# Own keys of dilation 16 counted in the masks of the dilation-4 attention units

**Profiler page.** One profiled execution on the slowest core, in us unless ns is written; L12 is line 12 of the kernel. 1 busy time (PEld: TensorE's weight loads), 2 busy tenths in 40 slices (PEclk: granted clock), 3 DMA queues, 4 the chain that ended last, 5 costly groups with the idle time before them and its releaser, 6 DMA issues.

```text
span 2090.5 us, 36379 instructions; the slowest of 8 cores (2069.6 to 2090.5 us)
## 1 busy us (share of the span) xinstructions
PE 1961.7 (94%) x13820; PEld 1196.6 (57%) x13820; DVE 888.1 (42%) x1332; ACT 507.8 (24%) x952; POOL 343.1 (16%) x341
## 2 busy tenths in 40 slices
PE   5979999999799999988899999999999999999997
PEld 2444444444346454557766666666666666666666
DVE  5166265256568331346544232333323242423236
ACT  3213320235533100459711201011010102010114
POOL 0000241103414110118566100000000000000000
PEclk9989999999899999999999999999999999999999
DMA  8987556865755987519666756445361717272404
GB/s 230 214 210 240 168 146 125 143 131 129 147 114 91 164 127 144 113 53 250 184 133 152 118 85 95 68 78 84 50 110 28 108 30 121 41 122 41 81 21 164
DMA packets 102984, 253.60 MB, mean 121 GB/s; under 512 B 41904, under 2 KB 49984, under 8 KB 94864
## 3 DMA queue, kind: packets, MB, share of 16 engines
q0 software_dynamic: 29040, 136.39, 41.5%
q1 hardware_dynamic: 73488, 114.84, 17.5%
q10 hardware_dynamic: 288, 0.05, 0.0%
HBM read 349.01 MB, written 38.63 MB: 185 GB/s over the span
## 4 chain that ended last, share of the span: by engine, by line
PE 73%; DMA 8%; DVE 7%; ACT 4%; issue 4%; POOL 2%; SPq 2%; DVEq 0%; ACTq 0%; POOLq 0%
PE ps L1053 22%; PE ps L1077 22%; PE ps L626 9%; PE ps L634 8%; PE ps L1017 5%; PE ps L963 3%; DMA Wt_n<-wflat 2%; DMA xc_n<-xo 2%; DMA v_own<-koutx_k 1%; DVE lan_p L1565 1%; DVE prod_t L1463 1%; DVE s_c L1467 1%; POOL rBp_p L1403 1%; DMA vscr<-vt_p 1%; DVE qst_t L1532 1%
## 5 line engine op out<-in xcount | busy, mean ns | idle before, releaser
L1077 PE MATMUL ps<-HT_m,wd_m 128*128 128x348 bf16 (+3 forms) x3072 | 453.7, 310 | 0.3 <-ACT HT_m L1359 0.3
L1053 PE MATMUL ps<-A_n,wu_m 128*128 128x348 bf16 (+1 forms) x3072 | 452.9, 310 | 0.0
L1053 PEld LDWEIGHTS ps<-A_n,wu_m 128*128 128x128 bf16 x3072 | 300.2, 98 | 151.2
L1077 PEld LDWEIGHTS ps<-HT_m,wd_m 128*128 128x128 bf16 x3072 | 299.9, 98 | 151.6 <-issue 0.6
L626 PE MATMUL ps<-A_n,Wt_n 128*128 128x348 bf16 (+4 forms) x1536 | 276.6, 340 | 26.6 <-ACT koutx_k L1190 9.5
L1765 DVE TENSOR_TENSOR x1T_o<-x1T_o,ps 128x348 f32<-128x348 f32 (+3 forms) x384 | 196.1, 515 | 238.0 <-PE ps L1077 238.0
L1359 ACT ACTIVATE HT_m<-rl_o 128x348 bf16<-128x348 f32 (+1 forms) x192 | 94.2, 492 | 744.1 <-DVE rl_o L1745 744.1
L1745 DVE SCALAR_TENSOR_TENSOR rl_o<-ps,rBo_n 128x348 f32<-128x348 f32 (+1 forms) x192 | 99.4, 519 | 350.3 <-PE ps L1053 344.3
L626 PEld LDWEIGHTS ps<-A_n,Wt_n 128*128 128x128 bf16 x1536 | 152.1, 101 | 136.4 <-issue 37.1
L634 PE MATMUL ps<-Wt_n,A_n 128*128 128x512 bf16 x912 | 206.6, 385 | 7.9 <-DMA Wt_n<-wflat 4.4
L634 PEld LDWEIGHTS ps<-Wt_n,A_n 128*128 128x128 bf16 x912 | 88.6, 99 | 113.6 <-issue 15.4
(11 more groups left out here) (319 smaller groups left out, 1916.0 us busy)
## 6 DMA issues: line engine op xcount, KB each, us to landing
wu_m<-wu_flat POOLq DMA_DIRECT2D x16, 2048.0 KB, 17.6
wd_m<-w_down POOLq DMA_DIRECT2D x16, 2048.0 KB, 27.6
Wt_n<-wflat POOLq DMA_DIRECT2D x26, 1024.0 KB, 16.9
xc_n<-xT SPq DMA_DIRECT2D x28, 512.0 KB, 5.5
xs_x<-xT SPq DMA_DIRECT2D x17, 512.0 KB, 9.3
xt_x<-xr POOLq DMA_DIRECT2D x11, 768.0 KB, 13.5
xres_o<-xo SPq DMA_DIRECT2D x16, 520.0 KB, 5.9
wo_o<-wo_flat POOLq DMA_DIRECT2D x8, 1024.0 KB, 10.9
```

Of the source, the lines that this page charges most:

```text
L1053: ins = e.o.matmul(ps[:, 0:n], lhsT=ub[:, kc, fc * 128:(fc + 1) * 128], rhs=A[:, kc, c0:c0 + n], start=kc == 0, stop=kc == 15)
L1077: ins = e.o.matmul(ps[:, 0:n], lhsT=wd[g % 2][:, fc, dc * 128:(dc + 1) * 128], rhs=HT[g % 2][:, fc, c0:c0 + n], start=f8 == 0, stop=f8 == 7)
```

**Old kernel.**

| | us |
|---|---|
| median of 3 runs | 2083.98 |
| lowest, highest | 2082.39, 2087.24 |
| the profiled execution | 2092.16 |
| its span (slowest core, 3) | 2090.5 |
| shortest span of a core (0) | 2069.6 |
| busy, core 3: PE | 1961.7 (94%) |
| DVE | 888.1 (42%) |
| ACT | 507.8 (24%) |
| POOL | 343.1 (16%) |

**Task.**

```python
DILATED_CONFIGS = ((128, 1), (512, 4), (2048, 16))

def strided_window_attention_prompt(q, k, v, dil, slopes):
    # each query t attends to t - j*dil, j = 0..SUB_WINDOW (t - j*dil >= 0)
    ...
    s = jnp.einsum('bnqhe,bnkhe->bnhqk', qb, kb) * (E ** -0.5)
    bias = -slopes[:, None, None] * (dil * dist).astype(jnp.float32)[None]
    s = jnp.where(valid[None, :, None], s + bias[None, None], -jnp.inf)
    lse = jax.nn.logsumexp(s, axis=-1)
    p = jnp.exp(s - lse[..., None])
    o = jnp.einsum('bnhqk,bnkhe->bnqhe', p.astype(v.dtype), vb)

outs, lses = [], []
for _, dil in DILATED_CONFIGS:
    o, lse = strided_window_attention_prompt(aq, ak, av, dil, slopes)
    outs.append(o)
    lses.append(lse)
att_o = combine_dilations(outs, lses)   # softmax over the lses as weights
```

**Change tried.** An own key of dilation 16 lies at a multiple of 16 behind its query, so it is also one of the keys that a dilation-4 unit scores. The change leaves out the two own units of dilation 16 and adds their weights into the mask of the dilation-4 units wherever the distance fits; that mask is now 512 columns wide instead of 256 used twice. A head has ten units instead of twelve, the values are loaded in four orders instead of five (37 tiles instead of 45), and the mask table has 832 columns a head instead of 704. The larger table reaches into the weight region, so it is loaded later, after that region is released, ahead of the first head's values. The first two blocks of output weights are loaded at the start and in the middle of the last head. Reciprocal and quotient of the first half of a head come at unit 1 of the next head instead of unit 0.

```diff
--- before.py
+++ after.py
@@ -52,17 +52,17 @@
     local = [dict(di=0, b=b) for b in range(4)]
     strided = [dict(di=1, r=r, hf=r // 2) for r in range(4)]
     coarse = [dict(di=2, hf=hf) for hf in range(2)]
-    own = [dict(di=3, hf=hf) for hf in range(2)]
-    return strided[0:2] + coarse[0:1] + own[0:1] + local + strided[2:4] + coarse[1:2] + own[1:2]
+
+    return strided[0:2] + coarse[0:1] + local + strided[2:4] + coarse[1:2]
 
 
 ABANKS = attn_banks()
 NB = len(ABANKS)
-FIRST_OF_HALF = {0: 0, 4: 1}
+FIRST_OF_HALF = {0: 0, 3: 1}
 LAG = 5
 NPT = 10
-NVG = 45
-AMW = 704
+NVG = 37
+AMW = 832
 FIN_POOL = (9, 11, 14)
 
 
@@ -548,7 +548,10 @@
     xt.append(Arena(nc, SF_START, "y").alloc("xt2", [128, 24, 128], BF16))
 
 
-    Y1 = Arena(nc, W_START, "a")
+    Y4 = Arena(nc, XC_START, "a")
+    amask = Y4.alloc("amask", [128, 8 * AMW], BF16)
+    valid = Y4.alloc("valid", [128, 256], BF16)
+    Y1 = Arena(nc, Y4.off, "a")
     vg = [Y1.alloc("vg0", [128, NVG, 128], BF16)]
     aq = Y1.alloc("aq", [128, 1024], BF16, 2)
     assert Y1.off <= W_START + 16384
@@ -563,10 +566,6 @@
     rec = Y3.alloc("rec", [128, 1024], F32)
     vg.append(Y3.alloc("vg2", [128, NVG, 128], BF16))
     assert Y3.off <= G_START - 6144
-    Y4 = Arena(nc, XC_START, "a")
-    amask = Y4.alloc("amask", [128, 8 * AMW], BF16)
-    valid = Y4.alloc("valid", [128, 256], BF16)
-    assert Y4.off <= W_START
     ssatt = rBo
 
 
@@ -748,16 +747,11 @@
             r, qv = b["r"], q[:, b["r"] * 256:b["r"] * 256 + 256].rearrange("p (a g j) -> p a g j", a=4, g=2)
             for c0, kt0, g in ((0, 1536, 0), (128, 2048, 0), (256, 2048, 1), (384, 2560, 1)):
                 ins = e.o.matmul(ps[:, c0:c0 + 128].rearrange("p (a j) -> p a j", a=4), lhsT=k[:, kt0 + r:kt0 + r + 509:4], rhs=qv[:, :, g, :], start=True, stop=True)
-        elif b["di"] == 2:
+        else:
             for n in range(8):
                 res = 2 * b["hf"] + n // 4 + 4 * (n % 4)
                 c0 = 512 * b["hf"] + n * 64
                 ins = e.o.matmul(ps[:, n * 64:(n + 1) * 64], lhsT=k[:, res:res + 2033:16], rhs=q[:, c0:c0 + 64], start=True, stop=True)
-        else:
-            qv = q[:].rearrange("p (r c b j) -> p r b c j", r=4, c=2, b=2)
-            for n in range(4):
-                r, bb = 2 * b["hf"] + n // 2, n % 2
-                ins = e.o.matmul(ps[:, n * 128:(n + 1) * 128].rearrange("p (c j) -> p c j", c=2), lhsT=k[:, 2048 + r + 4 * bb:3072:8], rhs=qv[:, r, bb], start=True, stop=True)
         ins.then_inc(*S["full"].hit("aS", h, i))
 
     def pe_values(e, h, i):
@@ -773,7 +767,7 @@
             Pv = P[:].rearrange("p (g s j) -> p s g j", g=4, s=16)
             for hf in range(2):
                 N, D = (PS.f32(x, h, hf)[:, :].rearrange("p (s b g j) -> p s b g j", s=8, b=4, g=2)[:, :, bb] for x in ("aN", "aD"))
-                sl, first = slice(8 * hf, 8 * hf + 8), (i, hf) == (4, 1)
+                sl, first = slice(8 * hf, 8 * hf + 8), (i, hf) == (3, 1)
                 e.o.matmul(N, lhsT=v[:, 2 * bb + 1, :], rhs=Pv[:, sl, 1:3, :], start=first, stop=False)
                 e.o.matmul(N[:, :, 0, :], lhsT=v[:, 2 * bb, :], rhs=Pv[:, sl, 0, :], start=False, stop=False)
                 e.o.matmul(N[:, :, 1, :], lhsT=v[:, 2 * bb + 2, :], rhs=Pv[:, sl, 3, :], start=False, stop=bb == 3 and hf == 0)
@@ -795,20 +789,12 @@
             e.o.matmul(D, lhsT=onesb[:], rhs=Pv[:, :, 1:3, :], start=first, stop=False)
             e.o.matmul(D[:, :, 0, :], lhsT=valid[:, 0:128], rhs=Pv[:, :, 0, :], start=False, stop=False)
             ins = e.o.matmul(D[:, :, 1, :], lhsT=onesb[:], rhs=Pv[:, :, 3, :], start=False, stop=False)
-        elif b["di"] == 2:
+        else:
             hf = b["hf"]
             for n in range(8):
                 res = 2 * hf + n // 4 + 4 * (n % 4)
-                e.o.matmul(PS.f32("aN", h, hf)[:, n * 64:(n + 1) * 64], lhsT=v[:, 21 + res, :], rhs=P[:, n * 64:(n + 1) * 64], start=False, stop=False)
-            ins = e.o.matmul(PS.f32("aD", h, hf)[:, :], lhsT=valid[:, 128:256], rhs=P[:], start=False, stop=False)
-        else:
-            hf = b["hf"]
-            N, D = (PS.f32(x, h, hf)[:, :].rearrange("p (r c b j) -> p r b c j", r=2, c=2, b=2) for x in ("aN", "aD"))
-            Pv = P[:].rearrange("p (r b c j) -> p r b c j", r=2, b=2, c=2)
-            for n in range(4):
-                e.o.matmul(N[:, n // 2, n % 2], lhsT=v[:, 37 + 2 * hf + n // 2 + 4 * (n % 2), :], rhs=Pv[:, n // 2, n % 2], start=False, stop=n == 3 and hf == 1)
-            for rr in range(2):
-                ins = e.o.matmul(D[:, rr], lhsT=onesb[:], rhs=Pv[:, rr], start=False, stop=rr == 1 and hf == 1)
+                e.o.matmul(PS.f32("aN", h, hf)[:, n * 64:(n + 1) * 64], lhsT=v[:, 21 + res, :], rhs=P[:, n * 64:(n + 1) * 64], start=False, stop=n == 7 and hf == 1)
+            ins = e.o.matmul(PS.f32("aD", h, hf)[:, :], lhsT=valid[:, 128:256], rhs=P[:], start=False, stop=hf == 1)
         ins.then_inc(*S["full"].hit("aO", h, i))
 
     def pe_att_ssq(e):
@@ -1319,7 +1305,7 @@
             if u < 8 * NB:
                 h, i = u // NB, u % NB
                 act_exp(e, h, i)
-                if h and i in (0, 4):
+                if h and i in (1, 4):
                     act_recip(e, h - 1, i // 4)
                 if h and i == 6:
                     act_square(e, h - 1)
@@ -1424,7 +1410,7 @@
         e.wait_ge(*S["et"].at(h, i))
         if u >= NPT:
             e.wait_ge(*S["full"].at("aO", (u - NPT) // NB, (u - NPT) % NB))
-        m0, reps, w = ((0, 2, 256), (256, 2, 256), (512, 8, 64), (576, 4, 128))[b["di"]]
+        m0, reps, w = ((0, 2, 256), (256, 1, 512), (768, 8, 64))[b["di"]]
         m0 += h * AMW
         exps = et[u // 2 % 4] if i % 2 else PS.f32("aS", h, i)
         e.o.tensor_mul(out=ptl[u % NPT][:].rearrange("p (a b) -> p a b", a=reps), in0=exps[:, :].rearrange("p (a b) -> p a b", a=reps),
@@ -1689,11 +1675,11 @@
                 h, i = u // NB, u % NB
                 if i % 2 == 0:
                     attn_mask(e, h, i, "ptd")
-                if h and i in (0, 4):
+                if h and i in (1, 4):
                     dve_quot(e, h - 1, i // 4)
                 if h and i == 6:
                     att_row(e, h - 1)
-                if h >= 2 and i == 10:
+                if h >= 2 and i == 8:
                     dve_ssatt(e, h - 1)
 
     def attn_scale(e, h):
@@ -1909,8 +1895,8 @@
             u, = k
             if u == 0:
                 e.wait_ge(*S["d_c2"].at("last"))
-            if u in (3 * NB, 5 * NB):
-                pool_wo(e, u // (2 * NB) - 1)
+            if u in (7 * NB, 7 * NB + 5):
+                pool_wo(e, u % 2)
             if u < 8 * NB:
                 h, i = u // NB, u % NB
                 if i % 2:
@@ -1999,7 +1985,6 @@
         for j in range(3):
             e.o.dma_start(out=v[:, 9 + 4 * j:13 + 4 * j, :], in_=s[1536 + 512 * j:2048 + 512 * j, :].rearrange("(p r) n -> p r n", r=4)).then_inc(*sem.hit(h))
         e.o.dma_start(out=v[:, 21:37, :], in_=s[0:2048, :].rearrange("(p r) n -> p r n", r=16)).then_inc(*sem.hit(h))
-        e.o.dma_start(out=v[:, 37:45, :], in_=s[2048:3072, :].rearrange("(p r) n -> p r n", r=8)).then_inc(*sem.hit(h))
 
     def sp_s0(e, h):
         if h >= 2:
@@ -2091,11 +2076,11 @@
             e.wait_ge(*S["d_kT"].at(1))
             for h in (6, 7):
                 e.wait_ge(*S[f"d_q{h % 2}"].at(h))
-            for dst, src in ((amask, amask_d), (valid, valid_d)):
-                e.o.dma_start(out=dst[:], in_=src).then_inc(*S["d_c2"].hit("last"))
             e.o.dma_start(out=akT[0][:], in_=kscr[0]).then_inc(*S["d_ak0"].hit(0))
         elif kind == "go" and k == (2, 0, 0):
             e.wait_ge(*S["full"].at("wrel", 12))
+            for dst, src in ((amask, amask_d), (valid, valid_d)):
+                e.o.dma_start(out=dst[:], in_=src).then_inc(*S["d_c2"].hit("last"))
             sp_values(e, 0)
             sp_keys(e, 0)
         elif kind == "samp":
@@ -2190,11 +2175,13 @@
         n = np.arange(128)[None, :]
         q1 = 16 * (n % 8) + 4 * (n // 8 % 4) + n // 32
         q4 = 4 * (n % 32) + n // 32
-        for di, (D, q) in enumerate(((1, q1), (4, q4))):
-            am[:, h, di * 256:di * 256 + 128] = weights(h, D, 128 + q - kk)
-            am[:, h, di * 256 + 128:di * 256 + 256] = weights(h, D, q - kk)
-        am[:, h, 512:576] = weights(h, 16, 128 + n[:, 0:64] - kk)
-        am[:, h, 576:704] = np.where(kk % 2 == n // 64, weights(h, 16, n % 64 - kk // 2), 0.0)
+        am[:, h, 0:128] = weights(h, 1, 128 + q1 - kk)
+        am[:, h, 128:256] = weights(h, 1, q1 - kk)
+        am[:, h, 256:384] = weights(h, 4, 128 + q4 - kk)
+        for j, back in ((384, 0), (512, 128), (640, 0)):
+            d = back + q4 - kk
+            am[:, h, j:j + 128] = weights(h, 4, d) + np.where(d % 4 == 0, weights(h, 16, d // 4), 0.0)
+        am[:, h, 768:832] = weights(h, 16, 128 + n[:, 0:64] - kk)
     c["amask"] = am.reshape(128, -1).astype(bf)
     m = np.arange(128)
```

**Estimate beforehand.** No engine was taken to fill the attention stage, ACT being tightest in its densest stretch; 101 steps of 0.99 us become 85 of some 1.04 us, 12 us less: 2084 - 12 = 2072 us, range 2066 to 2078.

**After the run.** Run time stayed within half a per cent, down by 0.48%.

The kernel after took 0.9952 of the time before, 95% interval 0.9929 to 0.9975, so about 10 us less (5 to 15) from 2085.6 us. A second set of rounds gave 0.9943, 0.9928 to 0.9957, 11.9 us less. The prediction was 12 us less, 2072 us, in a range of 2066 to 2078. On the 2084 us it started from, the two ratios give 2074 and 2072 us. The profiled execution took 2073.15 us, with a span of 2071.6 us on its slowest core, 5. The ratios compare executions in which both dies had the same granted clock; two of the first four of the kernel after had a lower one on one die and took 2181 and 2384 us.

What follows compares the result with a forecast made beforehand.

Steps and rivals of the forecast that it cites:

- the late loads: Two output-weight loads moved to the last head; each lands in 10.6 us, with some 15 and 10 steps available: no wait.
- a step (a unit): Attention stage: 101 steps of 0.99 us become 85 of some 1.04 us, 88.4 us in all, 12 us less.
- The work that comes once a head: Attention stage: reciprocals and squares, about 3.5 us of ACT a head, stay and fall on ten units, lengthening each.
- if ScalarE alone set it: Attention stage: were ACT alone the limit, the gain would be 9.4 us.
- TensorE's term: Attention stage: PE loses 64 score matmuls (7.2 us), 64 with values (6.7) and 32 sums (6.5): 20.4 us.
- ScalarE's term: Attention stage: ACT loses 16 exponentials at 0.59 us, 9.4 us.
- GpSimd's: Attention stage: POOL loses eight mask products at a mean of 1.34 us, 10.7 us.
- VectorE's: Attention stage: DVE loses eight mask products at a mean of 0.69 us, 5.5 us.
- the gain reaches the end: Output projection and MLP behind attention are nearly all TensorE in a row, so the 12 us reach the whole time.
- the late mask table: Wider mask table, loaded later while the DMA engines are almost idle; should land long before the attention stage.
- The way to a slower kernel: Shorter heads turn the saving into key waits; late output weights delay the projection some 8 us: about 2086 us; slower, 0.02.

**Why the time came out near the forecast, and by which cause.**

**The main cause, which the prediction had only by half.** The attention stage (a core's first score matmul to its first matmul of the output projection) shrank from 100.5 to 86.6 us (mean of the cores), by two parts of about equal weight. Leaving out two of twelve units a head, with their value load, gave 7.3 us alone (stage 93.2 us), and moving the first two output-weight loads to the last head gave 6.9 us alone (stage 93.6 us). With either in place, the other gave 7.0 or 6.6 us more. In whole time, the kernel before with the loads moved alone took 0.9974 of its time (0.9962 to 0.9986), and with both 0.9952 and 0.9943 in two measurements.

**The step that failed: the loads were judged only where they were moved to.** The prediction asked whether the late loads would be waited for, and found rightly that they would not. It never asked what these 2 MB had cost where they were. In the middle of the stage they ran beside the keys and values of the next head. On one core a head's keys landed 16.8 us after their issue, where that core's other keys took 5.5 to 8.9 us, and TensorE stood for 8.2 us. On all cores SyncE was also held for 6.1 to 11.5 us at the issue of the value loads behind the second output-weight load (1.5 to 2.0 us with the loads moved), so that the next keys were issued late. The waits for keys were 5.3 us a core and vanished when the loads alone were moved. The prediction had read this wait on one core, the slowest, where it was 1.5 us, and took it as a risk for the new kernel; on the other seven cores it was 1.6 to 10.3 us. On the prediction's core TensorE stood for 6.4 us more in stops for which the trace names nothing, against 1.3 us with the loads moved; waits for keys and such stops together cost every core 6.6 to 10.5 us before and at most 3.5 us with the loads moved. A third part goes with the clock. Where TensorE had stood for 8.2 us its granted clock fell to 0.50, the lower of its two levels (1.2 GHz). Of the 6.9 us that the move alone gave, 4.9 were idle time of TensorE and 2.0 its busy time for the same matmuls, at a mean granted clock of 0.96 instead of 0.93. The Trainium skill says under DMA: Bandwidth & Descriptors, "Issuing engines are not separate DMA queues", that transfers issued by different engines run on the same 16 DMA engines and interleave. This trace agrees: keys that SyncE had issued took 16.8 us to land when a 1 MB load issued by GpSimd followed 1.1 us behind them.

**The term that was mis-sized: what the units are worth.** The prediction took a step (a unit) as 0.99 us and let it grow to 1.04 us, for 12 us of gain from 16 steps. Both numbers had the waits in them that came with the loads, on the core that was read 1.5 us for keys and 6.4 us of the unexplained stops. With the loads out of the way, a step of the twelve-unit kernel takes 93.6 / 101 = 0.93 us and one of the ten-unit kernel 86.6 / 85 = 1.02 us, so the steps grew by 10%, not 5%, and the units gave 7 us, not 12. The two errors, of 5 us too much for the units and 7 us too little for the loads, nearly cancelled, and that is why the total fell in the range.

**Why the steps grew.** The work that comes once a head (two reciprocals, two quotients, a square) now falls on ten steps, as forecast. Another part was not forecast: the first value matmuls of a head must wait until VectorE has read the accumulators of the head before. Counted in steps the distance shrank from five to four, for the first half of a head because its quotient now comes at unit 1, for the second because its first unit now is unit 3 instead of 4; and this wait grew from 0.2 to 7.2 us a core. With the quotients of seven heads cut to a 32nd the stage fell from 86.6 to 83.3 us and the wait to 2.0 us. VectorE had 7.5 us less to do in that run, so at most 3.3 us are due to the wait.

**Which engine sets the stage: none alone.** The prediction gave 9.4 us as the gain if ScalarE alone set it. Taking 5.4 us from ScalarE in the twelve-unit kernel with late loads shortened the stage by 2.4 us; taking 2.9 us of busy time from TensorE shortened it by 0.5 us, about the difference between two executions of one kernel. ScalarE counts for a little under half of what it loses, TensorE for hardly anything. The rest passes through the chain of scores, exponential, mask and values; which link of it holds each step was not told apart.

**TensorE's term was twice too large.** The sum of the groups of matmuls gave 20.4 us; its busy time in the stage fell by 9.1 us from 80.9 (twelve units, early loads) to 71.7 us (ten units, same loads). A group's busy time counts the last matmul of each run of two or four with its full duration, though the next group's matmuls start within it, as these rows of the kernel before show (core 3: start, duration):

```profile
989.04 0.39 PE L746 MATMUL ps<-aq_a,akT_g 128*128 128x128 bf16 x4
989.26 0.39 PE L809 MATMUL ps<-ptlx_b,vg_a 128*128 128x128 bf16 x4
989.48 0.38 PE L811 MATMUL ps<-ptlx_b,onesb_c 128*128 128x256 bf16 x2
989.70 0.39 PE L746 MATMUL ps<-aq_a,akT_g 128*128 128x128 bf16 x4
```

Each run shows 0.38 or 0.39 us, and the next starts 0.22 us behind it. The 9.1 us over 160 matmuls, of 128 columns and one in five of 256, are 57 ns each. In a run of twelve units with late loads that left out 80 of them, 64 of 128 columns and 16 of 256, they were 37 ns each, so the saving depends on what stands beside them. The Trainium skill, TensorE: Matmul & The Clock Gate, in "Step-by-step: what each phase is for", says the drain of one matmul overlaps the next and gives 55.6 ns for 128 columns back to back; the trace agrees where matmuls stand back to back: 0.22 us for four of 128 columns are 55 ns each. The error cost nothing here, since TensorE's work does not set the stage. ScalarE's term (9.4 us forecast, 9.1 measured), GpSimd's (10.7 and 9.1) and VectorE's (5.5 and 5.9) were right or near.

**That the gain reaches the end** held: the stretch from the output projection on took 1050 to 1054 us in every one of these kernels, and nothing waited for the late mask table. The way to a slower kernel, key waits grown by shorter heads and a projection held up by late weights, did not come: the key waits are 0.1 us and 0.0 us in the two profiles of the kernel after, and TensorE waited for the output weights in only one of them, by at most 0.8 us on a core up to 1200 us of the span.

**What to carry to other kernels.**

When a load is moved, price the place that it leaves as well as the place that it goes to: look at what else lands in that stretch, on every core and not only on the slowest, since a wait for a load can be 1.5 us on one core and 10 us on another. When two changes come together, a two-by-two table of a stage's length costs two runs and shows what each is worth; a total that fits the forecast does not. Take what an engine gains from its busy time over a window, not from a sum over groups of pipelined instructions, and when a loop of units gets shorter, count how many steps are left between the last reader of a buffer and its next writer.

**What the runs showed of the hardware.**

SyncE's own issue of three value loads took 1.5 to 2.9 us in the middle of the stage after, and 6.1 to 11.5 us in the kernel before while an output-weight load was under way, though that load was issued by GpSimd: the issue itself was held while another engine's load ran.

TensorE's unexplained stops fell with the loads too: 2.4 us a core before and 1.1 with the loads moved; with ten units 2.1 and 1.1. One of them, 4.0 us in the middle of a group of four matmuls on core 3, came in a stretch with the DMA engines busy for 0.97 of the time; its cause was not found.

A wait costs more than its own length. Moving the loads took 6.6 us of waits for keys and unexplained stops from each core; 1.7 us of that came back as other idle time of TensorE and the same matmuls took 2.0 us less busy time, at a granted clock of 0.96 instead of 0.93: together the 6.9 us. On core 3 a group of four matmuls of 128 columns took 0.39 us ahead of its stop of 4.0 us and 0.63 us behind it.
